# Hybrid pooling and gated-recurrence block: first weights fetched tile by tile, the pool gate moved to the first values phase, and half of the read-out moved among the late values tiles

### Which function is being tuned?

```python
h = rmsnorm(x, norm_g)
proj = einsum('btd,de->bte', h, w_in)      # pool_in, pool_gate, q, f_logit, i_in, rec_gate
y_pool = causal_multiscale_pool(pool_in, pool_w, pool_scale) * silu(pool_gate)
f = lb + (1.0 - lb) * sigmoid(f_logit)
rec = hgrn2_chunked(heads(silu(q)), heads(1.0 - f), heads(i_in), heads(log(f)))
rec = rec * rsqrt(mean(rec * rec, -1) + EPS)
y_rec = rec.reshape(B, T, D_REC) * rec_norm_g * silu(rec_gate)
y = concatenate([y_pool, y_rec], -1)
return rmsnorm(x + einsum('bte,ed->btd', y, w_out), final_norm_g)
```

### What was edited?

Five things are changed together.

First, the first weights are loaded by SyncE, one k tile (192 KB) behind each k tile of x, and are split k tile by k tile; `keep_warm` has 12 repeats. SyncE starts the three loads into `w_raw` behind the 3rd, 6th and 8th first_low. Second, pg accumulates in `BZ` (`GATE`) and its units stand between values tiles 3 and 7 of group 0; its product with the gain (`pgain`) is a step of its own, behind pw. rg uses `BZ` too. Third, GpSimd no longer subtracts the token: VectorE does (`dsub`), and the four means lie in tiles of their own, so that only the last sum waits for VectorE. Fourth, out 0 to 6, the levels, read 0, rms 0 and yturn 0 stand among the values tiles of group 1, several of which are cut in two with a level between; the transposed y goes to `h_hi`, `h_lo`. Fifth, turns, tok pieces and the splits of group 1's values are moved apart.

```diff
-    + [("F", 3, 0, 8), ("turn", 0), ("evac", 3), ("chain", 2), ("F", 4, 0, 4), ("turn", 1), ("F", 4, 4, 8), ("chain", 3), ("turn", 2),
-       ("evac", 4), ("V", 0, 0, 0, 8), ("turn", 3), ("chain", 4), ("V", 0, 1, 0, 8)]
...
+    + [("F", 3, 0, 8), ("turn", 0), ("evac", 3), ("chain", 2), ("F", 4, 0, 4), ("turn", 1), ("F", 4, 4, 8), ("turn", 2), ("chain", 3),
+       ("evac", 4), ("V", 0, 0, 0, 8), ("V", 0, 1, 0, 2), ("turn", 3), ("V", 0, 1, 2, 8), ("chain", 4)]
+    + own("q", 0, 1, 2) + [("state", 0, 1), ("V", 0, 2, 0, 8)]
+    + own("q", 3, 4, 5) + [("state", 0, 2), ("dsub", 0), ("diff", 0), ("V", 0, 3, 0, 8)]
+    + own("q", 6, 7) + [("qout",)] + own("pg", 0) + [("state", 0, 3), ("V", 0, 4, 0, 8), ("tok", 0)]
+    + own("pi", 0, 1) + [("dsub", 1), ("diff", 1)] + own("pg", 1) + [("state", 0, 4), ("tok", 1), ("V", 0, 5, 0, 8)]
+    + own("pi", 2, 3) + [("dsub", 2), ("diff", 2)] + own("pg", 2, 3) + [("state", 0, 5), ("V", 0, 6, 0, 8)]
+    + own("pi", 4, 5) + [("dsub", 3), ("diff", 3)] + own("pg", 4, 5) + [("state", 0, 6), ("V", 0, 7, 0, 8)]
+    + own("pg", 6, 7) + [("pgout",)] + own("pi", 6, 7) + [("diffout",), ("state", 0, 7)]
+    + [("F", 5, 0, 4), ("turn", 4), ("split", ("V", 1, 0)), ("F", 5, 4, 5), ("tok", 2), ("split", ("V", 1, 1)), ("F", 5, 5, 7), ("tok", 3), ("F", 5, 7, 8)]
+    + [("evac", 5), ("chain", 5), ("split", ("V", 1, 2)), ("F", 6, 0, 7), ("turn", 5), ("F", 6, 7, 8), ("evac", 6), ("chain", 6), ("split", ("V", 1, 3)),
+       ("F", 7, 0, 7), ("turn", 6), ("F", 7, 7, 8),
        ("evac", 7), ("chain", 7), ("V", 1, 0, 0, 8)]
...
+    + own("pw", 0, 1) + [("pgain",), ("pwout",), ("V", 1, 1, 0, 2), ("turn", 7), ("keys",), ("V", 1, 1, 2, 7), ("tok", 4), ("V", 1, 1, 7, 8)]
+    + own("rg", 0, 1) + [("level", 0), ("state", 1, 1), ("V", 1, 2, 0, 4), ("level", 1), ("V", 1, 2, 4, 8), ("level", 2)]
+    + own("rg", 2, 3, 4) + [("state", 1, 2), ("tok", 5), ("V", 1, 3, 0, 4), ("level", 3), ("V", 1, 3, 4, 8), ("level", 4)]
+    + own("rg", 5, 6, 7) + [("rgout",), ("state", 1, 3), ("V", 1, 4, 0, 4), ("level", 5), ("V", 1, 4, 4, 8)]
+    + out(0, 1, 2) + [("state", 1, 4), ("level", 6), ("V", 1, 5, 0, 4), ("level", 7), ("V", 1, 5, 4, 8)]
+    + out(3, 4, 5) + [("state", 1, 5), ("level", 8), ("V", 1, 6, 0, 6), ("read", 0), ("V", 1, 6, 6, 8)]
+    + out(6) + [("state", 1, 6), ("rms", 0), ("V", 1, 7, 0, 6), ("yturn", 0), ("V", 1, 7, 6, 8)]
+    + out(7) + [("state", 1, 7)] + out(8) + [("read", 1), ("rms", 1)] + out(9, 10) + [("yturn", 1), ("split", OUT[13])]
+    + out(11, 12, 13) + [("res", 0)] + out(14, 15)
...
+            sp.dma_start(w_raw[:, first_cols(0)], w_first[:, first_cols(0)]).then_inc(first_loaded[0], 16)
             sp.dma_start(X[0][:, HALF:T], x_t[0][:, HALF:T]).then_inc(x_loaded[0], 16)
             for k in range(1, KT):
                 sp.dma_start(X[k], x_t[k]).then_inc(x_loaded[k], 16)
+                sp.dma_start(w_raw[:, first_cols(k)], w_first[:, first_cols(k)]).then_inc(first_loaded[k], 16)
...
-                if n == 0:
-                    sp.wait_ge(flo_ready, 2)
-                elif n < RAW:
-                    sp.wait_ge(flo_ready, 3)
+                if n < RAW:
+                    sp.wait_ge(flo_ready, (3, 6, 8)[n])
...
-                if unit == ("pg", 5):
+                if unit == ("rg", 3):
                     sp.wait_ge(zs_ready, HEADS)
                     load_gain(0)
...
+            window_sum(0, sumA, hb)
+            pool.wait_ge(sum_ready, 1)
+            window_mean(0, Dg, sumA)
+            window_sum(1, sumB, sumA)
+            pool.wait_ge(sum_ready, 2)
+            pool.wait_ge(mean_ready, 1)
+            window_sum(2, sumA, sumB)
+            pool.wait_ge(sum_ready, 3)
+            window_mean(1, sumB, sumB)
+            pool.wait_ge(dlo_ready, 1)
+            window_sum(3, Dg, sumA)
+            pool.wait_ge(sum_ready, 4)
+            window_mean(2, sumA, sumA)
+            window_mean(3, Dg, Dg)
...
-            for c in range(len(FIRST_CHUNKS)):
-                act.dma_start(w_raw[:, chunk_cols(c)], w_first[:, chunk_cols(c)]).then_inc(first_loaded[c], 16)
...
+            first_high(0)
             high_x(0, 1)
...
+            for k in range(1, KT):
                 high_x(k)
+                first_high(k)
+                square_x(k - 1)
                 if k == 6:
                     split(EARLY[0])
+            square_x(KT - 1)
             split(EARLY[1])
...
+            def less_token(g):
+                dve.wait_ge(mean_ready, g + 1)
+                dve.tensor_tensor(DIFF[g], DIFF[g], hb[:, :, 0:P], ALU.subtract).then_inc(d_ready, 1)
...
-            keep_warm(16)
+            keep_warm(12)
...
-                        pe.wait_ge(zs_ready, {4: 1, 5: 4, 7: 6}[h])
+                        pe.wait_ge(*{4: (zs_ready, 1), 5: (pgate_step, 1), 7: (zs_ready, 6)}[h])
```

More of the change, by code:

```diff
@@ L17 @@
 RAW = 3
-FIRST_CHUNKS = [(0, 1), (1, 4), (4, 8)]
 PLACE = (3, 0, 1, 2)
@@ L56 @@
[L56 to L60, removed]
-       ("evac", 7), ("chain", 7), ("V", 1, 0, 0, 8)]
@@ L62 @@
[L62 to L67, removed]
@@ L68 @@
-    + own("rg", 4, 5, 6, 7) + [("rgout",), ("state", 1, 6), ("level", 6), ("V", 1, 7, 0, 8), ("level", 7), ("state", 1, 7)]
-    + out(0, 1) + [("level", 8)] + out(2, 3) + [("read", 0)] + out(4) + [("read", 1)] + out(5, 6) + [("rms", 0), ("yturn", 0)]
-    + out(7) + [("rms", 1)] + out(8, 9, 10) + [("yturn", 1)] + out(11, 12, 13) + [("res", 0)] + out(14, 15)
+    + [("F", 3, 0, 8), ("turn", 0), ("evac", 3), ("chain", 2), ("F", 4, 0, 4), ("turn", 1), ("F", 4, 4, 8), ("turn", 2), ("chain", 3),
+       ("evac", 4), ("V", 0, 0, 0, 8), ("V", 0, 1, 0, 2), ("turn", 3), ("V", 0, 1, 2, 8), ("chain", 4)]
@@ L77, in ring_units @@
     for step in BODY:
-        if step[0] == "F" and step[2] == 0:
+        if step[0] == "F" and step[3] == KT:
             units.append(("F", step[1]))
@@ L98, in schedule @@
         ended = ("F", step[1]) if step[0] == "F" and step[3] == KT else step[1] if step[0] == "own" else None
-        if ended is not None and RING_AT[ended] + RING < len(UNITS):
+        if ended is not None and RING_AT[ended] + RING < len(UNITS) and ("split", UNITS[RING_AT[ended] + RING]) not in BODY:
             steps.append(("split", UNITS[RING_AT[ended] + RING]))
-        if step[0] == "F" and step[1] in (5, 6) and step[3] == KT:
-            steps += [("split", unit) for unit in values_units(1)[2 * (step[1] - 5):2 * (step[1] - 5) + 2]]
     return steps
@@ L185, in build_program @@
         SIG = FS[2]
+        y_hi, y_lo = (t[:, :, P:2 * P] for t in (h_hi, h_lo))
+        res = FS[0]
         ones = region[:, 0:P]
@@ L202, in build_program @@
         x_half_loaded = sem("x_half_loaded")
-        first_loaded = [sem(f"first_loaded{c}") for c in range(len(FIRST_CHUNKS))]
+        first_loaded = [sem(f"first_loaded{k}") for k in range(KT)]
         w_loaded = [sem(f"w_loaded{i}") for i in range(RAW)]
@@ L234, in first_cols @@
             return slice(k * FCOLS, (k + 1) * FCOLS)
-        def chunk_cols(c):
-            return slice(FIRST_CHUNKS[c][0] * FCOLS, FIRST_CHUNKS[c][1] * FCOLS)
-        def chunk_of(k):
-            return next(c for c, (a, b) in enumerate(FIRST_CHUNKS) if a <= k < b)
         def raw(n):
@@ L576, in _ @@
             first_low(0)
-            low_x(1)
-            first_low(1)
-            add_square(1)
-            low_x(2)
-            add_square(2)
-            low_x(3)
-            first_low(2)
-            add_square(3)
-            for k in range(4, KT):
+            for k in range(1, KT):
                 low_x(k)
-                add_square(k)
+                first_low(k)
+                if k > 1:
+                    add_square(k - 1)
                 if k == 6:
                     split(EARLY[0])
+            add_square(KT - 1)
             dve.wait_ge(lb_exp, 1)
@@ L642, in q_out, with gate_out, gate_gain @@
                                          op1=ALU.mult).then_inc(q_ready, 1)
-            def gate_out(count, step, ready):
+            def gate_out(count, step):
                 dve.wait_ge(own_sig, count)
-                dve.scalar_tensor_tensor(out=gate[:], in0=OWN[:], scalar=rin[:, 0:1], in1=SIG[:], op0=ALU.mult,
+                dve.scalar_tensor_tensor(out=gate[:], in0=GATE[:], scalar=rin[:, 0:1], in1=SIG[:], op0=ALU.mult,
                                          op1=ALU.mult).then_inc(step, 1)
+            def gate_gain(count, step, ready):
                 dve.wait_ge(step, 1)
```

132 lines of the change are left out of this document (58 added, 74 removed).

### What does the profiler show before the change?

How to read it: one execution, slowest core, us unless ns; L and a number is a source line. 1 busy time by engine, 2 the same in 40 slices (tenths; PEclk the granted TensorE clock), 3 DMA queues, 4 the chain that set the end, 5 groups by cost and what they waited for, 6 DMA issues and landing times.

```text
span 336.5 us, 3876 instructions; the slowest of 8 cores (329.5 to 336.5 us)
## 1 busy us (share of the span) xinstructions
PE 305.6 (91%) x1552; PEld 259.2 (77%) x1552; DVE 193.4 (57%) x207; ACT 133.2 (40%) x154; POOL 38.0 (11%) x22
## 2 busy tenths in 40 slices
PE   8499999998999989999769899999997999894962
PEld 7388888887888878998658688888886888793742
DVE  1399719969644354650673847427760536586454
ACT  3699146232333333450534134342241224246442
POOL 0000000000695612550000000000000000000000
PEclk9989999999999999999959999999998799999698
DMA  7973560321043343132550608425353116366351
GB/s 182 335 243 125 173 197 3 101 89 62 0 127 125 125 125 117 36 127 98 144 168 2 188 9 213 136 80 189 60 142 112 59 67 189 125 185 204 119 179 62
DMA packets 12257, 42.23 MB, mean 125 GB/s; under 512 B 1488, under 2 KB 1872, under 8 KB 12240
## 3 DMA queue, kind: packets, MB, share of 16 engines
q1 hardware_dynamic: 11664, 40.41, 38.9%
q10 hardware_dynamic: 576, 1.59, 1.8%
HBM read 41.46 MB, written 0.52 MB: 125 GB/s over the span
## 4 chain that ended last, share of the span: by engine, by line
PE 72%; DMA 10%; DVE 8%; ACT 6%; issue 2%; SPq 0%; ACTq 0%
PE BW L867 23%; PE BX L888 10%; DMA w_raw<-w_units 7%; PE BZ L845 7%; PE BY L960 3%; PE BX L932 3%; PE BX L845 3%; PE BX L801 3%; PE BY L1005 3%; PE BW L801 3%; PE BY L801 3%; DMA kT<-x_t 3%; ACT w_hi L385 3%; PE BW L845 3%; PE BX L901 3%; DVE w_lo L565 3%
## 5 line engine op out<-in xcount | busy, mean ns | idle before, releaser
L565 DVE TENSOR_TENSOR w_lo<-w_raw,w_hi 128x1024 fp32r<-128x1024 f32 x55 | 75.5, 1381 | 79.4 <-ACT w_hi L385 78.3
L385 ACT ACTIVATE w_hi<-w_raw 128x1024 fp32r<-128x1024 f32 x55 | 58.2, 1059 | 66.4 <-PE BX L888 21.5
L867 PE MATMUL BW<-v_hi,h_hi 128*128 128x512 f32 x128 | 51.3, 401 | 0.0
L867 PE MATMUL BW<-v_lo,h_hi 128*128 128x512 f32 x128 | 50.0, 391 | 0.0
L867 PE MATMUL BW<-v_hi,h_lo 128*128 128x512 f32 x128 | 49.8, 389 | 0.0
L448 ACT ACTIVATE v_pre<-BW,rin 128x512 f32<-128x512 f32 x14 | 9.6, 689 | 63.6 <-PE BW L867 63.6
L867 PEld LDWEIGHTS BW<-v_lo,h_hi 128*128 128x128 f32 x128 | 24.0, 188 | 5.2
L867 PEld LDWEIGHTS BW<-v_hi,h_lo 128*128 128x128 f32 x128 | 24.1, 188 | 4.6
L867 PEld LDWEIGHTS BW<-v_hi,h_hi 128*128 128x128 f32 x128 | 24.1, 188 | 4.5
L1005 PEld LDWEIGHTS BY<-Q,region 128*128 128x128 f32 x112 | 14.4, 205 | 3.9 <-issue 3.6
L1005 PE MATMUL BY<-Q,region 128*128 128x64 f32 x112 | 14.5, 286 | 3.0 <-DVE m_lo L667 1.8
(11 more groups left out here) (181 smaller groups left out, 545.0 us busy)
## 6 DMA issues: line engine op xcount, KB each, us to landing
w_raw<-w_units SPq DMA_DIRECT2D x63, 512.0 KB, 4.5
rinB<-gains SPq DMA_DIRECT2D x3, 512.0 KB, 6.2
kT<-x_t SPq DMA_DIRECT2D x2, 512.0 KB, 11.4
w_raw<-w_first ACTq DMA_DIRECT2D x1, 768.0 KB, 13.6
w_raw<-w_first ACTq DMA_DIRECT2D x1, 576.0 KB, 10.3
kT<-x_t SPq DMA_DIRECT2D x2, 256.0 KB, 3.8
v_own<-x_t SPq DMA_DIRECT2D x1, 512.0 KB, 14.0
S<-x_t SPq DMA_DIRECT2D x1, 512.0 KB, 15.2
```

The source lines that it names most:

```text
L385: act.activation(split_target(unit, w_hi, v_hi), raw(n), ACT.Copy).then_inc(hi_ready, 1)
L565: dve.tensor_tensor(split_target(unit, w_lo, v_lo), raw(n), split_target(unit, w_hi, v_hi).bitcast(f32), ALU.subtract).then_inc(lo_ready, 1)
L867: mm = pe.matmul(BW[:, t % 2 * HALF:(t % 2 + 1) * HALF], x[:, k, tile], w[:, cols], start=(k == 0 and i == 0), stop=(k == KT - 1 and i == ...
```

### How fast was the old version?

| what | us |
|---|---|
| median of 3 runs (337.18 to 339.51) | 337.28 |
| the profiled execution, its device time | 338.33 |
| its span on the slowest core (core 7) | 336.5 |
| spans of the eight cores | 329.5 to 336.5 |
| TensorE, VectorE, ScalarE, GpSimd busy in the span | 305.6, 193.4, 133.2, 38.0 |
| mean granted TensorE clock on core 7 | 0.960 |

### What was predicted before the run?

TensorE was taken to bound the kernel, with waits and slow clock of 33.7 us. Gains 7.3 - 0.5 + 1.8 - 0.5 + 9.2 + 6.5 + 8.2 = 32.0, less 1.5, gave span 306.0 and time 307 (range 301 to 317).

### What happened to the run time?

Change in run time: -7.1%.

The changed kernel takes 312.88 us, median of four runs (312.44 to 313.12), where the kernel before took 337.23 in the four runs beside it. The ratio is 0.929, 95% interval 0.925 to 0.933: 24.4 us less. The forecast was 307.0, so the sign, the range and four fifths of the gain of 30.3 us came as said, and 5.9 us did not. Their median in the profiled execution of the changed kernel is 309.2 us (the kernel before: 332.95).

The account below looks back on a forecast made before the run.

Parts of the forecast that it names:

- The front: Start of the kernel: first product at 6.2 instead of 7.5 us, wait of 4.4 and slow 1.6 go, 7.3 us gained.
- the 0.5 kept for the early splits: Early splits after the front: later loads could cost 0 to 2 us; 0.5 was subtracted from the gain.
- The price set for the warm-up: 24 warm-up matmuls at the start: a later change of pace costs up to 4.1 us, an earlier saves 0.8; taken as 0.
- The first values phase: Values tiles of group 0: two waits of 0.9 go, 1.8 us gained, less 0.5 for the gate; slowed splits called hidden.
- Between the groups: Around tok 2 and turn 6: waits of 5.0 and 1.7 and 2.5 of slow clock go, 9.2 us gained.
- Late levels and tail: Second values phase and read-out: 6.5 us gained at the levels, 8.2 in the tail after taking 2 as left over.
- the 3.5 us kept here: Reserves: 2 us for waits left in the tail, 1.5 for cutting tiles and small waits.
- From span to time: End of the sum: span 306.0 plus 1.8, minus 1.0, gives 306.8, say 307.
- its three signs of being wrong: Whole kernel: a wait above 3 us anywhere, a stretch at half clock, or a first head 3 behind 46.
- Loads: Rival after F 3: loads set the pace, slower than before if landings exceed 13.2 us; 380 at 15; chance 0.03.
- The late waits: Rival in the late tiles: VectorE's parts late at five of seven, 9 to 10 us lost, 316; chance 0.22.
- its rival's price: Rival at the start: k tiles late by 0.6 each or pace missed by 4.1, most of 7.3 lost, 312; chance 0.11.

Follow-up runs that it names:

- GpSimd as before: Changed kernel with its third part undone: GpSimd subtracts the token itself and waits for VectorE's low difference before each further mean; 306.71 us in its one time.
- small GpSimd instructions: Changed kernel with each GpSimd instruction of the window means on 8 or 16 columns of each k tile instead of 112 to 144; one time of 307.19 us.

### Why was the prediction right, and where it failed?

Spans are set against the forecast's 306.0; the slowest core took 310.9.

**The front: mis-sized by 2.7 us.** Head 3 began at 46.09, against 50.16 before and near 43 in the forecast, on the wrong side of the bound of 46. K tile 1 came without a wait, as said. Wrong was the term "k tile 0 is there near 4.9": on core 3 bytes came at 138 GB/s, the first product at 8.04 and not 6.2 (1.8 us), and then the clock was down (1.7). Of these 3.5 us the 0.5 kept for the early splits came back, as none of them was waited for, and 0.3 was not taken apart. The price set for the warm-up, 0 to 4.1, was for the pace of its matmuls, and it was taken at 0. The 2.3 us without work behind it was the real one, and four more repeats took about 1 us off the slowest core in both kernels in which they were tried. "185 GB/s" was one core's rate, and the time is that of the slowest of eight.

**The first values phase: the step that failed, 4.3 us.** The forecast kept 0.5 us for the gate at the end of this phase, which was not waited for, and put GpSimd's packed work at nothing: it said of three splits at 2.4 "7.3 us against 9 us to their use, hidden". The splits took 2.6 to 3.3 each on average, and the first three were indeed hidden; the trace of the kernel with GpSimd as before has them at 8.18 us for three and no wait. What was not counted is the next in the same queue: a subtraction of 3.42 behind them, with ScalarE held behind it and the evacuation of the values and two more splits behind that. 0.94 + 2.15 + 1.7 of lower clock make 4.8, against 0.5 kept. The forecast had the right view before it: it quoted the contention as worth 1 us more and did not follow the queue. The runs confirm cause and size: over all executions 4.8 us come back with small GpSimd instructions, and 4.8 with GpSimd as before (5.6 in the profiled ones).

**Between the groups: right.** Forecast 9.2. No wait above 0.3 us is left in this stretch, and with the old order the kernel is 8.1 slower (8.7 over all executions), though by another wait than the one of before. The mechanism named for it (the evacuation behind a load) was therefore not what this experiment put to the test.

**Late levels and tail: right by the trace, with too much kept.** Forecast 6.5 for the levels and 8.2 for the tail, with 2 kept. No wait at a level is left; no run put the levels back. The read-out undone costs 16.0, twice its 8.2, but by waits that the kernel before did not have in this size (9.2 where it had 4.7, and four at a state), so it shows that the new place of the read-out matters, and not the size of the forecast's term. The tail left 0.2 us and not 2, and from 125 to 270 us, with most of the cut tiles, TensorE stood for 0.4 and not 1.5. The front and the first phase alone would give 306.0 + 2.7 + 4.3 = 313.0. The span came 2.1 lower, at 310.9, since of the 3.5 us kept here only 0.6 was used; the other 0.8 was not taken apart. That the miss is 4.9 and not 7.0 is thus luck in part: two steps that cost more than said, beside reserves that were not needed.

**From span to time: 1.2 us.** The profiled execution was 1.7 above its span, as assumed, but 0.2 below its median, where the one before was 1.05 above. Of this 0.2 lies in rounding 306.8 to 307, so 4.9 + 1.0 make the 5.9.

**The signs.** The forecast said what would show it. K tile 1 without a wait and no wait at tok 2, turn 6 or a level came. Not so: the waits sum to 6.7 us and not under 6, the first product was at 8.04, head 3 began at 46.09, and the last matmul ended at 304.5 and not near 300. Two of its three signs of being wrong are there, head 3 behind 46 and a stretch near half clock, 0.60 from 116.77 to 121 us. A wait above 3 us is not.

**The rivals.** Loads did not set the pace: transfers of units took a median 4.1 us. The late waits did not return. The front fell short by half of its rival's price. The wait that took the place of those removed came where the forecast had looked and found 2 us of room.

### What carries over to other kernels?

When a slowed instruction is "hidden", go on down its queue: price the next instruction of that engine, and each engine that stands in order behind it, since it is the queue and not the instruction that is late. Moving work from an idle engine to a busier one is a change of order as well as of load; here four subtractions that kept nobody waiting on GpSimd cost some 3 us on VectorE, beside a GpSimd whose work was packed. For the start of an eight-core kernel read the loads of all eight cores and price the slowest, and judge a change there by the slowest core too, as the median core did not show what the longer warm-up gave.

### What did the runs show of the hardware?

A VectorE instruction of 128x1024 with two inputs in SBUF takes 1.23 us alone and up to 3.42 beside GpSimd's instructions of the same size (3.70 beside its product on 1152 columns), and GpSimd's mean takes 2.40 alone in the kernel before and 3.28 beside VectorE here. VectorE's product with one input in PSUM, one a single column and one in SBUF took 1.27 in the same stretch, and 1.27 in the kernel before at 120.83 us, where GpSimd was idle. The Trainium skill, "SBUF — State Buffer", Who interferes with whom, says that the two engines share one pair of ports under an exclusive lock, where the later one waits for the whole instruction, and that a VectorE instruction with at most one SBUF input, outside its modes that use both ports, stays out of it. The rows agree with both: beside GpSimd's mean none is above the sum of the two alone, 1.23 + 2.40 = 3.63.

TensorE's clock did not answer to equal waits in the same way. In the changed kernel it was down at the first products on core 3, after 2.3 us without work, and not on core 1, after 1.6. A wait of 1.8 us there was followed by a clock of 0.79 from 6 to 14 us on core 3 with 12 warm-up repeats (GpSimd as before, the second time), and by 1.00 on core 1 with 16. In the middle, cores 0, 5 and 6 waited 2.1 to 2.2 us at the same token turn, and in 107.9 to 125 us core 0 had a mean of 0.90 while the other two stayed at 1.00 (2.4 GHz). Cores 5 and 6 are the two whose spans are the shortest, 307.1 and 307.4.

The start is uneven. With all cores loading, one core got 114 and another 195 GB/s from 1 to 6 us in the same execution, and which core it was changed from run to run: core 1 had 157 GB/s here and 189 in the kernel with GpSimd as before.
